# Hybrid encoder block on eight cores: norm of x ahead of the filter network, silu(z) written over the padded x0 rows, transposes of u into four PSUM banks

**Trace summary.** The page is one execution under the profiler, slowest core; times in us unless marked ns, Lnnn a source line. Parts: engine busy times, 40 slices in busy tenths (PEclk is TensorE's granted clock), DMA queues, the critical chain, the costliest instruction groups (busy, mean ns, idle before and its releaser), DMA issues.

```text
span 1091.6 us, 15731 instructions; the slowest of 8 cores (1084.2 to 1091.6 us)
## 1 busy us (share of the span) xinstructions
PE 965.2 (88%) x5548; PEld 541.6 (50%) x5600; DVE 687.5 (63%) x771; ACT 449.7 (41%) x669; POOL 124.4 (11%) x136
## 2 busy tenths in 40 slices
PE   1497599979989989998998998999889999999997
PEld 0342268634448753445874444876334444444343
DVE  3877738995865998574899577499922222222277
ACT  2975643423663434565342376343412211222143
POOL 4447000010000010000001000000100001333200
PEclk9798889999999998999998999999899999999999
DMA  8922503178211319320126721111696507013097
GB/s 271 221 62 24 73 20 71 42 176 148 62 25 59 74 55 201 116 38 21 60 53 167 147 72 25 47 53 43 175 223 196 77 1 137 18 17 61 21 258 262
DMA packets 57909, 105.65 MB, mean 97 GB/s; under 512 B 3747, under 2 KB 40421, under 8 KB 55528
## 3 DMA queue, kind: packets, MB, share of 16 engines
q1 hardware_dynamic: 19790, 80.41, 23.0%
q0 software_dynamic: 36448, 23.60, 17.5%
q10 hardware_dynamic: 1594, 0.64, 0.3%
HBM read 110.92 MB, written 17.30 MB: 117 GB/s over the span
## 4 chain that ended last, share of the span: by engine, by line
PE 71%; DVE 13%; issue 6%; DMA 4%; ACT 4%; ACTq 1%; DVEq 0%; POOLq 0%
PE ps L465 68%; DMA s_AR<-w_pool_out 2%; DMA s_pbs<-pool_bs 2%; DVE s_AR L1188 1%; DVE s_AR L1263 1%; DVE s_HT L1147 1%; DVE s_AR L1294 1%; DVE s_AR L1254 1%; DVE s_AR L1256 1%; DVE s_AR L1255 1%; ACT s_AR L913 1%; PE ps L650 1%; PE ps L533 1%; DVE s_AR L1285 1%; DVE s_AR L1219 1%
## 5 line engine op out<-in xcount | busy, mean ns | idle before, releaser
L465 PE MATMUL ps<-s_AR 128*128 128x256 bf16 (+1 forms) x2285 | 348.2, 308 | 6.8 <-ACT s_AR L913 3.5
L465 PEld LDWEIGHTS ps<-s_AR 128*128 128x128 bf16 x2304 | 225.1, 98 | 118.5 <-issue 9.0
L465 PE MATMUL ps<-s_HT,s_AR 128*128 128x512 bf16 x1024 | 234.9, 382 | 14.3 <-ACT s_AR L896 8.0
L465 PE MATMUL ps<-s_HT,s_PW 128*128 128x512 bf16 x768 | 191.1, 405 | 25.5 <-ACT s_AR L947 17.8
L465 PEld LDWEIGHTS ps<-s_HT,s_AR 128*128 128x128 bf16 x1024 | 100.3, 98 | 138.7 <-issue 21.0
L465 PEld LDWEIGHTS ps<-s_HT,s_PW 128*128 128x128 bf16 x768 | 77.7, 103 | 127.8 <-issue 52.9
L1188 DVE SCALAR_TENSOR_TENSOR s_AR<-s_AR,s_cw 128x1536 f32<-128x1536 f32 x96 | 123.8, 1330 | 17.6 <-ACT s_AR L907 12.3
L1363 DVE TENSOR_TENSOR s_AR<-ps,s_AR 128x512 bf16<-128x512 f32 x32 | 22.1, 691 | 91.6 <-PE ps L465 91.6
L1370 DVE TENSOR_TENSOR s_AR<-ps,s_AR 128x512 f32<-128x512 f32 x32 | 22.1, 691 | 88.4 <-PE ps L465 88.4
L1178 DVE TENSOR_TENSOR s_AR<-ps,s_AR 128x512 bf16<-128x512 f32 x64 | 41.6, 690 | 37.9 <-PE ps L465 37.2
L465 PE MATMUL ps<-s_PW,s_AR 128*128 128x512 bf16 x246 | 59.0, 379 | 2.5 <-DMA s_AR<-w_pool_out 2.1
(11 more groups left out here) (118 smaller groups left out, 1063.2 us busy)
## 6 DMA issues: line engine op xcount, KB each, us to landing
s_AR<-ftab SPq DMA_DIRECT2D x32, 512.0 KB, 3.8
s_AR<-itab SPq DMA_DIRECT2D x16, 1024.0 KB, 13.2
s_AR<-x SPq DMA_DIRECT2D x16, 512.0 KB, 19.3
s_PW<-w_in POOLq DMA_DIRECT2D x16, 512.0 KB, 10.8
s_PW<-x SPq DMA_DIRECT2D x16, 512.0 KB, 8.0
out<-s_PW SPq DMA_DIRECT2D x16, 512.0 KB, 6.2
s_AR<-w_in POOLq DMA_DIRECT2D x8, 512.0 KB, 25.9
yhs<-s_AR SPq DMA_DIRECT2D x4, 1024.0 KB, 5.6
```

The source lines that it names most:

```text
L465: last = e.matmul(out, lhsT=l, rhs=r, start=(start and i == 0), stop=(stop and i == len(pairs) - 1))
```

**Timings so far.**

| what | value |
|---|---|
| time, median of 3 runs | 1094.69 us (1093.81 to 1188.75) |
| profiled execution, its own time | 1093.12 us |
| its span, slowest core (core 6) | 1091.6 us; cores 1084.2 to 1091.6 us |
| granted clock by core | 0.958 to 0.974 |
| TensorE busy | 965.2 us (88%) |
| VectorE busy | 687.5 us (63%) |
| ScalarE busy | 449.7 us (41%) |
| GpSimd busy | 124.4 us (11%) |
| DMA moved | 105.65 MB |

**Computes.**

```python
def reference(x, g_norm, w_in, b_in, conv_w, conv_b, ...):       # x: (8, 2048, 1024) float32
    h = rms_norm(x, g_norm[l])
    proj = h @ w_in[l] + b_in[l]                                  # 1024 -> 8192 columns
    hy_in, hy_z = proj[..., :o1], proj[..., o1:o2]
    pl_in, pl_z = proj[..., o2:o3], proj[..., o3:o4]
    gates = jax.nn.sigmoid(proj[..., o4:].reshape(B, L, N_BRANCHES, D))
    uc = centred_short_conv(hy_in, conv_w[l], conv_b[l])          # 3 taps along the sequence
    x0, x1, v = uc[..., :Dh], uc[..., Dh:2 * Dh], uc[..., 2 * Dh:]
    k_fwd, k_bwd = implicit_filters(L, ...)                       # 3 sine layers of width 64, exp decay
    v = bidir_long_conv(v * x1, k_fwd, k_bwd, hyena_d[l])
    y_h = v * x0 * jax.nn.silu(hy_z)
    out_h = y_h @ w_hyena_out[l]
    y_p = multiscale_pool_mixer(pl_in, pool_w[l], pool_b[l], pool_scale[l]) * jax.nn.silu(pl_z)
    out_p = y_p @ w_pool_out[l]
    merged = gates[..., 0, :] * out_h + gates[..., 1, :] * out_p
    x = x + merged @ w_out[l]
    return rms_norm(x, g_final)
```

**Patch.** Start: the small parameters are split. `ident` and `g_norm` get a semaphore of their own (`ld_n`), the network's weights come with `ld_f1`, and five others move to the SP queue behind x. The norm of x runs first; network steps 0 and 1 come near its end, and steps 2 to 7 in pairs between the u projections of the first quarter. The first load of the u weights is issued at the start. In each quarter the transposes of u use four banks, the second group of transposes stands in the middle of the z projection, and silu(z) is written over the rows of `pb0`, so that it no longer shares a buffer with the pooling gate. `gate_product` moves behind `level2` of the first frequency block, and for the second channel chunk behind most of the pooling products. As `pb0` is now read until the gate product, `load_u` and slab 0 wait for `x_gg` instead of `x_cv` and `x_c0`.

```diff
--- before.py
+++ after.py
@@ -170,8 +170,8 @@
         ps = st.enter_context(nc.psum_tensor("ps", [128, 4096], F32))
 
 
-        ld_par, ld_f1, ld_w4, ld_d, ld_dlt, ld_wu, ld_wx, ld_band, ld_pw, ld_wl, ld_wz, ld_gf = (
-            sem(n) for n in ("ld_par", "ld_f1", "ld_w4", "ld_d", "ld_dlt", "ld_wu", "ld_wx", "ld_band", "ld_pw", "ld_wl",
+        ld_par, ld_n, ld_f1, ld_w4, ld_d, ld_dlt, ld_wu, ld_wx, ld_band, ld_pw, ld_wl, ld_wz, ld_gf = (
+            sem(n) for n in ("ld_par", "ld_n", "ld_f1", "ld_w4", "ld_d", "ld_dlt", "ld_wu", "ld_wx", "ld_band", "ld_pw", "ld_wl",
                              "ld_wz", "ld_gf"))
 
         st_w, ld_wq, st_yp, ld_yp, st_yh, ld_yh = (
@@ -398,6 +398,8 @@
                 e.dma_start(out=xs(a), in_=x_d[a * 128:(a + 1) * 128, :]).then_inc(ld_x[a], 16)
                 if a == 1:
                     e.dma_start(out=w4, in_=fw4_d).then_inc(ld_w4, 16)
+            for o, i in ((bin_sb, bin_d), (cw_sb, cw_d), (cb_sb, cb_d), (negt_sb, negt_d), (pbs_sb, pbs_d)):
+                e.dma_start(out=o[:, :], in_=i).then_inc(ld_par, 16)
             e.dma_start(out=dsf[0:65, :], in_=hd_d.partition_broadcast(65)[:, 0, :]).then_inc(ld_d, 16)
             e.wait_ge(w_sp, 12)
             e.dma_start(out=wsp_d, in_=WS.rearrange("p q k c -> p (q k c)")).then_inc(st_w, 16)
@@ -468,9 +470,7 @@
             def filt(fs):
                 li, wsb, src, p, kdim, _, _ = steps[fs]
                 if fs == 0:
-                    e.wait_ge(ld_f1, 48)
-                if fs == 2:
-                    e.wait_ge(ld_par, 144)
+                    e.wait_ge(ld_f1, 80)
                 if li > 0:
                     e.wait_ge(f_sin, 2 * li - 1 + p)
                 if fs >= 2:
@@ -480,7 +480,7 @@
 
             def transpose_x(a):
                 if a == 0:
-                    e.wait_ge(ld_par, 144)
+                    e.wait_ge(ld_n, 32)
                 e.wait_ge(x_na if a % 2 else x_nd, a // 2 + 1)
                 if a >= 4:
                     e.wait_ge(h_ok, a - 3)
@@ -527,10 +527,10 @@
                 for g in range(4):
                     n = 4 * (2 * q + cc) + g
                     e.wait_ge(u_mul, n + 1)
-                    if n >= 2:
-                        e.wait_ge(u_cp, n - 1)
+                    if cc:
+                        e.wait_ge(u_cp, n - 3)
                     for k in range(4):
-                        t = e.transpose(out=bank_bf(g % 2)[:, k * 128:(k + 1) * 128],
+                        t = e.transpose(out=bank_bf(g)[:, k * 128:(k + 1) * 128],
                                         in_=ut(cc)[:, (4 * g + k) * 128:(4 * g + k + 1) * 128], identity=ident[:, :])
                     t.then_inc(u_tr, 1)
 
@@ -670,23 +670,23 @@
                         e.wait_ge(p_pt, n - 1)
                     group(bank(b0 + 1), [(pwt[:, c, dc], pool[:, c, r * 512:(r + 1) * 512]) for c in range(2)]).then_inc(p_o, 1)
 
-            filt(0)
-            filt(1)
             for a in range(16):
                 transpose_x(a)
-                if a == 13:
-                    filt(2)
-                    filt(3)
+                if a == 11:
+                    filt(0)
+                    filt(1)
 
             for q in range(4):
                 if q == 0:
                     u_proj(0, 0, 0)
+                    filt(2)
+                    filt(3)
+                    u_proj(0, 0, 1)
                     filt(4)
                     filt(5)
-                    u_proj(0, 0, 1)
+                    u_proj(0, 1, 0)
                     filt(6)
                     filt(7)
-                    u_proj(0, 1, 0)
                     u_proj(0, 1, 1)
                     for ch in range(16):
                         time_filter(0, ch)
@@ -701,8 +701,9 @@
                     u_proj(q, 1, 1)
                 x0_proj(q, 0, range(4))
                 u_transpose(q, 0)
-                z_proj(q, 0, range(4))
+                z_proj(q, 0, range(2))
                 u_transpose(q, 1)
+                z_proj(q, 0, range(2, 4))
                 cosines(q, 0)
                 pool_in(q, range(0, 2))
                 sines(q, 0)
@@ -839,28 +840,23 @@
                     e.wait_ge(x_tr, a - 3)
                 e.activation(out=xn(a), in_=xs(a), func=AF.Copy, scale=rs_sb[:, a:a + 1]).then_inc(x_na, 1)
 
-            for o, i in ((fb_sb, fb_d), (fw1_sb[0:66, :], fw1_d), (zT[0:66, :], zT_d)):
+            for o, i in ((ident, ident_d), (gn_sb, gn_d)):
+                e.dma_start(out=o[:, :], in_=i).then_inc(ld_n, 16)
+            for o, i in ((zT[0:66, :], zT_d), (fw1_sb[0:66, :], fw1_d), (fb_sb, fb_d), (fw2_sb, fw2_d), (fw3_sb, fw3_d)):
                 e.dma_start(out=o[:, :], in_=i).then_inc(ld_f1, 16)
-            for o, i in ((ident, ident_d), (gn_sb, gn_d), (fw2_sb, fw2_d), (fw3_sb, fw3_d), (bin_sb, bin_d), (cw_sb, cw_d),
-                         (cb_sb, cb_d), (negt_sb, negt_d), (pbs_sb, pbs_d)):
-                e.dma_start(out=o[:, :], in_=i).then_inc(ld_par, 16)
-            filt_arg(0)
-            filt_arg(1)
             square(0)
             square(1)
-            filt_sin(0)
-            filt_sin(1)
             for p in range(8):
                 std(p)
                 if p + 1 < 8:
                     square(2 * p + 2)
                     square(2 * p + 3)
                 norm(2 * p + 1)
-            filt_arg(2)
-            filt_arg(3)
-            filt_sin(2)
-            filt_sin(3)
-            e.wait_ge(ld_par, 144)
+            filt_arg(0)
+            filt_arg(1)
+            filt_sin(0)
+            filt_sin(1)
+            e.wait_ge(ld_par, 80)
 
             def decay(q, ch):
                 n = 16 * q + ch
@@ -911,7 +907,7 @@
                 for g in range(4):
                     e.wait_ge(u_tr, 4 * (2 * q + cc) + g + 1)
                     e.activation(out=KU[:, 2, 4 * g:4 * g + 4, cc * 128:(cc + 1) * 128],
-                                 in_=bank_bf(g % 2)[:, 0:512].rearrange("p (k c) -> p k c", k=4),
+                                 in_=bank_bf(g)[:, 0:512].rearrange("p (k c) -> p k c", k=4),
                                  func=AF.Copy).then_inc(u_cp, 1)
 
             def x_evac(q, cc, rs):
@@ -922,8 +918,7 @@
                         if cc == 0:
                             e.wait_ge(x_pad, 2 * (q + 1))
                         else:
-                            e.wait_ge(x_cv, 4 * gc)
-                            e.wait_ge(x_c0, gc)
+                            e.wait_ge(x_gg, 4 * gc)
                     e.activation(out=prow(pb0, r), in_=bank(4 + r), func=AF.Identity,
                                  bias=bin_sb[:, gc:gc + 1], scale=1.0).then_inc(x_ev, 1)
 
@@ -939,16 +934,14 @@
                 gc = 2 * q + cc
                 n = 4 * gc + r
                 e.wait_ge(z_mm, n + 1)
-                if cc == 0 and r < 2:
-                    if q:
-                        e.wait_ge(p_yp, 8 * q)
-                else:
-                    e.wait_ge(x_gg, n - 1)
-                e.activation(out=sz(n), in_=bank(4 + r), func=AF.Silu, bias=bin_sb[:, 24 + gc:25 + gc],
+
+                if r == 0:
+                    e.wait_ge(x_cv, 4 * gc + 4)
+                e.activation(out=prow(pb0, r), in_=bank(4 + r), func=AF.Silu, bias=bin_sb[:, 24 + gc:25 + gc],
                              scale=1.0).then_inc(z_sl, 1)
 
 
-            def copy_c(q, fc):
+            def copy_cu(q, fc):
                 n = 4 * q + fc
                 e.wait_ge(f_c, 3 * n + 1)
                 if fc == 0:
@@ -956,11 +949,18 @@
                 else:
                     e.wait_ge(l1s, 2 * n)
                 e.activation(out=CP, in_=bank(1), func=AF.Copy).then_inc(cp_c, 1)
+
+            def copy_ck(q, fc):
+                n = 4 * q + fc
                 e.wait_ge(f_c, 3 * n + 3)
                 if n:
                     e.wait_ge(l2, 4 * n)
                 e.activation(out=X3[:, 0:4, 0:256], in_=ps[:, 1024:2048].rearrange("p (s c) -> p s c", s=4),
                              func=AF.Copy).then_inc(kx_c, 1)
+
+            def copy_c(q, fc):
+                copy_cu(q, fc)
+                copy_ck(q, fc)
 
             def copy_s(q, fc):
                 n = 4 * q + fc
@@ -1001,9 +1001,7 @@
                     dc = 2 * q + k // 4
                     b0 = 4 + 2 * (k % 2)
                     e.wait_ge(p_z, n + 1)
-                    if k < 2:
-                        e.wait_ge(x_gg, 8 * q + 7 + k)
-                    else:
+                    if n >= 2:
                         e.wait_ge(p_yp, n - 1)
                     e.activation(out=sz(n), in_=bank(b0), func=AF.Silu, bias=bin_sb[:, 40 + dc:41 + dc],
                                  scale=1.0).then_inc(p_sz, 1)
@@ -1018,22 +1016,27 @@
             for q in range(4):
                 if q == 0:
                     u_evac(0, 0, 0)
+                    filt_arg(2)
+                    filt_arg(3)
+                    e.wait_ge(st_w, 16)
+                    u_center(0, 0, 0)
+                    filt_sin(2)
```

(67 more changed lines are left out.)

**After the run.** Slower: a run takes 1.7% more time than it did.

The changed kernel takes 1113.5 us (median of four runs, 1110.8 to 1117.0), against 1094.7 for the kernel before; the ratio is 1.017, with a 95% interval from 1.013 to 1.022. It is about 19 us slower, and beyond the noise. In some executions of either kernel the cores of one die run at a lower granted clock and end later (1188.75 us, in the range quoted for the kernel before, is one); these are left out of every time and ratio here.

The account below looks back on a forecast made before the run. It took TensorE to carry the kernel, busy 88% of the span, with 71% of the chain of waits through it. Start 9 plus quarters 25, minus weight stalls 12 and slabs 10, gave 12 us: 1082 us, range 1066 to 1099.

Parts of the forecast that it names:

- the start: Before the u projections: norm bounded by x's arrival, h complete near 51; network steps interleaved with the u stage; 9 us gained.
- the quarters: x0 projection to cosines: four banks start cosines and VectorE's filter products about 6 us earlier; four quarters give 25 us.
- 22 given back: Two losses: 12 us from late loads of the next u weights and 10 us from the late first merge slab.
- the late loads: Next u weights load after the gate products, near 256 instead of 230.1: 4 us stall, three times, 12 us; slab 10 us.
- the slabs: Merge: first slab goes out after ly, near 790; slab 1 would land near 820 instead of 809.8, 10 us lost.
- the three stalls: u projections wait for late weights; two loads need about 14 us; 4 us of stall, three times, 12 us.
- The stretch from cosines to inverse: VectorE's filter products before the inverse: moving 2.6 us of gate products inside that run changes nothing at its end.
- The strongest way to the slower side: Late weight loads meet stores and tables, take 26 us, stall 15 us three times, slabs 20 us late; ends near 1105.
- The 0.70 for "within 2%": Chance given to a whole-kernel time within 2% of before; faster by over 2% had 0.24, slower 0.06.

**Why the prediction was wrong.**

The main cause: silu(z) is written over the padded x0 rows, which lie where the next u weights and slab 0 go. So these loads can start only after the gate products (the gated x0 branch times silu(z)), 2 us after the inverse has begun instead of 22 us ahead of it, and they no longer land within it. On the slowest core TensorE waits for them four times, 29.7 us in all, and the u stages behind three of the waits take 7.2 us longer at a lowered clock. With these loads made early again (and silu(z) of the second chunk written elsewhere) the changed kernel took 1079.8 us instead of 1113.5; with only these loads made late the kernel before took about 1117 instead of 1093. Both directions show it. Against the prediction (9 us for the start and 25 for the quarters gained, 22 given back) three steps failed, by nearly the same amount: the late loads cost 10.7 us more than forecast, the start brought 9.9 less and the quarters 9.3 less.

**The late loads were seen, and sized for a middling core.** The prediction gave them 4 us of stall three times, from the time of two loads alone (about 14 us), and 10 us for the slabs: 22 us in all. On the fastest core they cost less than that: waits of 9.7 us in all, u stages as long as before, and a span of 1078.8 us, below the predicted 1082. But the metric is the slowest of eight cores. There the second load of a pair needed 15.0 to 18.9 us and the waits were 8.0, 6.3, 5.8 and 9.7 us; the time from the start of an inverse to the next projection grew from 60.1 to 85.6 us in sum and the u stages behind it from 114.0 to 121.2, together 32.7 us against 22. By terms: the three stalls were sized at 12 us and cost 17 (each is the wait less the 1 us that TensorE waited there before); the slabs were sized at 10 and cost 8.6, with slab 0, whose load waits for the gate products, as the late one; and the clock behind the waits, put at nothing, cost 7.2.

**The stretch from cosines to inverse was said not to change.** The prediction let the gate products that move into VectorE's run of filter products cost nothing at its end. It grew from 407.6 to 421.2 us in four quarters, 3.4 us each. Two things make it up. The first is on VectorE: the 2.5 us of gate products of the first chunk now stand inside its solid run, as foreseen. What was to pay for them, the gate products taken out of the end of the run, was eaten: silu(z) of the second chunk, writing over the x0 rows, waits for their convolution, ScalarE holds the copy of the last sines behind it, and VectorE stands idle for 2.0 us. So VectorE's first product of the pooling, and with it TensorE's last wait before the inverse, comes 2.2 to 2.7 us later. The second is TensorE's clock: the inverse starts right behind the pooling products of TensorE, and these took 10.3 us at a granted clock of 0.83 in three quarters, behind waits of 2.7 to 2.9 us, but 8.6 us at 1.00 in the one where the wait was 1.4 us, as in the first and last quarters of the kernel before. That is 1.7 us in each of three quarters, 5 of the 13.6 us. Without the silu's wait for the convolution the 2 us on VectorE came back, but the stretch shrank by only 1.0 to 1.4 us a quarter, because TensorE then waited 7.4 to 7.8 us each time and ran the same pooling products at 0.74 to 0.85. So of the 25 us forecast for the quarters 29.4 came between x0 projection and cosines, where the four banks, with the split z projection and ScalarE's new order, take away the waits for a bank copy, and 13.6 were given back at once: 15.7 us are left. Which of those three brings the 29.4 was not tested apart.

**The start was to bring 9 us and brought none.** The norm did end earlier, but the u projections begin at 58.3 instead of 62.0 us, and not near 51: the load of x on the chain of waits lands at 37.7 us, and the loads of x take 23.9 us in the median (before 19.3). Beside them now run the two loads of u weights issued at 1.6 and 2.6 us, which before were issued at 27.2 and 28.3; that these are what delays x was not tested apart. What TensorE had gained by the end of the first quarter's u projections (92.9 instead of 103.7 us) was lost behind them. The last network step now ends near 103 us instead of 93.5, and the filter in time waits 20.5 us for a PSUM bank, where it waited 9.0 us before. The rows of core 3:

```profile
109.64 2.66 DVE L1191 SCALAR_TENSOR_TENSOR s_AR<-s_AR,s_cw 128x1536 f32<-128x1536 f32 x2 [8.80 <-ACT s_AR L903]
...
115.17 2.47 DVE L1181 TENSOR_TENSOR s_AR<-ps,s_AR 128x512 bf16<-128x512 f32 x4
...
115.99 1.01 PE L467 MATMUL ps<-s_WB,s_HA 128*128 128x512 bf16 x2 [20.50 <-DVE s_AR L1181]
```

VectorE reaches the first filter evacuation (L1181) only after a convolution that waited for ScalarE's `u_center` (L903), which stood behind the last sines and eight decays. The start alone, put into the kernel before, has the same wait of 20.5 us and gave a ratio of 1.000 (0.997 to 1.003).

**The sum for the slowest core**: start -0.9, quarters +15.7, late loads and clock -32.7, the rest -0.5, which makes -18.4 us; the span grew by 18.5 us, from 1091.6 to 1110.1. The prediction had 9 + 25 - 12 - 10 = +12.

**The strongest way to the slower side had the right place and the wrong sizes.** It said that the late loads would meet the stores and tables, take 26 us and stall 15 us three times, with the slabs 20 us late, and end near 1105. By its own terms it ends near 1126 (9 + 25 - 45 - 20 is 31 us slower), so the 1105 does not follow. The loads took 15.0 to 18.9 us and the three stalls were 8.0, 6.3 and 5.8 us; the kernel still ended at 1113.5, because the gains were smaller and the clock took its part. The range that ended at 1099 was too narrow for a kernel in which the time from the issue of a load to its use had just been cut from 37 us to about 12: 4 us of stall could not be taken as a fixed price when the landing times of one and the same load already ran from 23.5 to 33.2 us on one core of the kernel before. The 0.70 for "within 2%" covers the measured 1.7%, but by luck: the forecast lay on the other side, and the interval reaches 2.2%.

**What to carry to other kernels.**

A buffer that is lent to one more user ends its loan later, and the DMA that refills it starts later: look up that DMA's issue, its landing and its consumer first, and count the slack that is left, not the mean stall. Where the metric is the slowest of several cores, a DMA that loses its slack costs what it costs on the unluckiest core, plus the clock behind the wait. And a wait moved from one engine to TensorE is not free there either: the matmuls behind it may run slower. An idle gap closed at one end of a stage (here 29 us, mostly waits for a bank copy) shows in the time only if nothing else in the change gives it back; the two kept apart would have shown it: with banks, start and the new order of ScalarE's copies alone the kernel took 1072.3 us, against 1092.7 before.

**What the runs showed of the hardware.**

The two cores 0 and 1, 2 and 3, 4 and 5, 6 and 7 did not wait alike. In the profiled execution of the changed kernel the even core of each pair waited 9.7 to 14.4 us for `w_in` and the odd one 21.5 to 29.7, and the spans within a pair lay 14 to 22 us apart; in the other executions they lay 9 to 30 us apart, with the even core the slower one in some pairs. With early loads they lay 0.4 to 4.9 us apart in the profiled execution. The Trainium skill (HBM Reference, Specifications (TRN2)) says that the two cores of a pair form a domain and share its memory bandwidth; that each pair has one core with short waits and one with long ones would fit it, but no run here loaded on one core of a pair alone, so the cause of the unequal waits stays open.

After an 8.0 us wait of TensorE the granted clock was 0.72 within the wait and 0.81 in the 14.4 us of projections behind it, a mix of the two levels of 1.2 and 2.4 GHz, and the u stage took 40.6 us instead of 38.0. After a wait of 2.5 us on another core the clock stayed at 1.00 and the stage took 38.0. But in the kernel before with only the loads made late a wait of 3.4 us was followed by 0.79 in 14.2 us and a u stage of 40.9 us, and in the pooling products of the changed kernel waits of 2.7 to 2.9 us were followed by 0.83 over 10.3 us (8.6 us at 1.00 behind a wait of 1.4 us). So the length of the wait alone does not order these cases: 3.4 us cost a u stage as much as 8.0 us did.
